# Two attention stages of a hybrid decoder trunk: rotary swap on VectorE, scores on half the partitions, and a new order of VectorE's work in sliding attention

**Profile.** The page is one execution under the profiler, slowest core; times in us unless marked ns, Lnnn a source line. Parts: engine busy times, 40 slices in busy tenths (PEclk is TensorE's granted clock), DMA queues, the critical chain, the costliest instruction groups (busy, mean ns, idle before and its releaser), DMA issues. The chain is left out here.

```text
span 2876.7 us, 29302 instructions
## 1 busy us (share of the span) xinstructions
PE 2606.7 (91%) x10360; PEld 1423.6 (49%) x10360; DVE 791.1 (27%) x1422; ACT 428.6 (15%) x1035; POOL 161.1 (6%) x231
## 2 busy tenths in 40 slices
PE   6999999999994999999994999999997599999993
PEld 4667676644642444444432584764463244444441
DVE  3334252422235111111105251443224411111114
ACT  2122121201310000000001051330121000000001
POOL 0000000000000000000004000000000000000003
PEclk9999999999996999999996999999998699999996
DMA  5010101104225999999984102010003599999996
GB/s 198 23 30 15 37 16 64 36 0 173 89 88 185 400 400 404 403 403 403 403 318 146 31 9 72 10 37 0 30 11 139 193 398 403 403 404 402 403 402 236
DMA packets 203987, 562.20 MB, mean 195 GB/s; under 512 B 33040, under 2 KB 70800, under 8 KB 203792
## 3 DMA queue, kind: packets, MB, share of 16 engines
q1 hardware_dynamic: 181888, 492.59, 44.8%
q0 software_dynamic: 12000, 42.74, 4.2%
q10 hardware_dynamic: 10032, 25.96, 2.3%
HBM read 506.19 MB, written 55.05 MB: 195 GB/s over the span
## 5 line engine op out<-in xcount | busy, mean ns | idle before, releaser
L1661 PE MATMUL pair<-W,yT 128*128 128x512 f32 x1056 | 466.0, 600 | 0.0
L397 PE MATMUL pair<-W,yT 128*128 128x512 f32 x768 | 337.8, 597 | 7.1 <-PEq L92 4.6
L1661 PEld LDWEIGHTS pair<-W,yT 128*128 128x128 f32 x1056 | 199.5, 191 | 241.5 <-issue 239.2
L1674 PE MATMUL pO<-hT,yT 128*64 128x512 f32 x1056 | 235.6, 599 | 12.9 <-ACT yT L1767 11.9
L397 PEld LDWEIGHTS pair<-W,yT 128*128 128x128 f32 x768 | 144.9, 192 | 180.3 <-issue 177.5
L1703 PE MATMUL pair<-W,yT 128*128 128x512 f32 x528 | 232.3, 593 | 0.0
L535 PE MATMUL pU<-hT,W 128*128 128x256 f32 x768 | 174.7, 380 | 6.2 <-ACT raw L626 3.1
L535 PEld LDWEIGHTS pU<-hT,W 128*128 128x128 f32 x768 | 142.5, 190 | 29.3 <-issue 7.3
L1703 PEld LDWEIGHTS pair<-W,yT 128*128 128x128 f32 x528 | 97.7, 190 | 112.1 <-issue 112.1
L1674 PEld LDWEIGHTS pO<-hT,yT 128*64 128x64 f32 x1056 | 75.7, 137 | 151.6 <-issue 151.6
L1808 DVE TENSOR_TENSOR tmp<-probT,pair 128x512 f32<-128x512 f32 x33 | 22.7, 688 | 460.7 <-ACT probT L1746 460.7
(11 more groups left out here) (249 smaller groups left out, 2673.2 us busy)
## 6 DMA issues: line engine op xcount, KB each, us to landing
W<-in_moe_w_gate_up_dram SPq DMA_DIRECT2D x132, 1024.0 KB, 13.4
hT<-in_moe_w_gate_up_dram SPq DMA_DIRECT2D x132, 1024.0 KB, 16.8
W<-in_moe_w_down_dram SPq DMA_DIRECT2D x66, 1024.0 KB
yT<-in_moe_w_down_dram SPq DMA_DIRECT2D x66, 1024.0 KB, 13.7
y_rows<-prob ACTq DMA_DIRECT2D x33, 512.0 KB, 6.7
y_rows<-qk SPq DMA_DIRECT2D x31, 512.0 KB, 14.4
W<-in_hyb_w_in_dram SPq DMA_DIRECT2D x24, 512.0 KB, 3.7
y_rows<-yT ACTq DMA_DIRECT2D x66, 128.0 KB, 6.3
```

The lines of the kernel that those rows point to most:

```text
L397: ins = nc.tensor.matmul((A, B)[c % 2][:, 512 * h:512 * h + 512], yT[:, k, c * P:(c + 1) * P], w_out[:, k, 512 * h:512 * h + 512], start=( ...
L1661: ins = nc.tensor.matmul(A[:, 512 * h:512 * h + 512], xt_l[:, k, :], gu_l[:, k, 512 * h:512 * h + 512], start=(k == 0), stop=(k == KD - 1))
L1674: ins = nc.tensor.matmul(pO[HS * (1 - h):HS * (1 - h) + HS, :], xt_s[:, k, :], gu_s[:, k, 512 * h:512 * h + 512], start=(k == 0), stop=(k ...
```

**Starting point.**

| | us |
|---|---|
| median of 3 runs | 2879.64 (2878.17 to 2880.61) |
| the profiled execution | 2878.55 |
| its span, first to last instruction | 2876.7 |
| hybrid stage, four turns | 68.0 to 561.1 |
| sliding attention, projections of turn 1 | 1562.8 to 1655.9 |
| sliding attention, steps of turn 1 | 1655.9 to 1740.3 |
| sliding attention, turn 2 | 1740.3 to 1914.5 |

**Task.**

```python
# layer 0: hybrid mixer; layer 1: sliding-window attention; both: residual add
# hybrid: p = h @ w_in; 512 channels of gated short convolution, and differential attention:
#   4 heads, each with two 64-wide query/key maps m and one 128-wide value, partial rotary on q, k
s = einsum('bqhmd,bkhmd->bhmqk', qblk, k) * 64**-0.5      # causal
p = softmax(s);  a = p[:, :, 0] - lam * p[:, :, 1];  o = a @ v
# sliding window of 128, 16 query heads, 4 key/value heads of 64, blocks of 128 queries x 256 keys,
# a learned sink per head as one more column of the softmax
pr = softmax(concat([s, sink]))[..., :-1];  o = pr @ v;  out = o @ w_out + b_out
# rotary: only the first 16 of 64 channels of a head turn: x1*c - x2*s, x2*c + x1*s (8 + 8)
# then in each layer: cross-attention into 256 memory tokens, and a hierarchical mixture of experts
```

**Patch.**

- **Rotary swap.** Both `swap_halves` are gone. VectorE permutes partitions within groups of 32 with `stream_shuffle` (raw into tmp; for hybrid keys into qk[:, 2, :]), and the multiply by sin reads that instead of C. rope_step counts four steps per tile.
- **Scores over 64 partitions.** No zeroed key tiles. In hybrid, map 0 takes partitions 0 to 63 of queries and keys, map 1 takes 64 to 127, alternating, masks after both; scores(n) waits once for both exponentials of n-1. In sliding attention, query tile 2g+t holds the four heads of g (partition half u, tile t), so the weight columns are loaded in another order and the bias is rearranged at setup into `win_bias` by four small VectorE instructions instead of one; the keys of g are needed in both halves, and SP copies them with two DMAs (64 partitions x 4 KB each) after the rotary part; scores(0) waits for that. Masks come first, one matmul for two heads.
- **Normalization before the product.** POOL multiplies the probabilities by the reciprocal of the sum (128x1024 per step), turn waits for that, and probabilities have three buffers (the third is `raw`).
- **weigh turned round.** V is stationary (64 columns), the transposed probabilities move (256 columns), into the upper or lower 64 partitions of pO or pU; the result is already transposed. turn_out and the scaling are gone; ScalarE stores from pO or pU.
- **Order.** PE: scores(s+2), weigh(s-1), turn(s). ScalarE: store(s-1), exponentials(s+2). VectorE: maxima(s+2), sum and reciprocal of s+1, and then the whole copy of s.

```diff
-                    nc.vector.tensor_scalar(q_bias[:], q_bias[:], 0.125, None, ALU.mult)
+                    for g in range(2):
+                        for h in range(2):
+                            nc.vector.tensor_scalar(by_tile[64 * h:64 * h + 64, :, g, :],
+                                                    by_head[64 * g:64 * g + 64, :, h, :], 0.125, None, ALU.mult)
...
# hybrid, PE
                     def scores(j, n):
                         w = (n + 1) * P
+                        pe.wait_ge(exped, j * 16 + 2 * n)
+                        for f in range(0, w, 512):
+                            f1 = min(w, f + 512)
+                            for m in range(2):
+                                half = slice(64 * m, 64 * m + 64)
+                                nc.tensor.matmul((A, B)[m][:, f:f1], qk[half, 0, n * P:(n + 1) * P],
+                                                 qk[half, 1, f:f1], start=True, stop=f1 != w)
                         for m in range(2):
-                            pair = (A, B)[m]
-                            pe.wait_ge(exped, j * 16 + 2 * (n - 1) + m + 1)
-                            for f in range(0, w, 512):
-                                f1 = min(w, f + 512)
-                                nc.tensor.matmul(pair[:, f:f1], qk[:, 0, n * P:(n + 1) * P],
-                                                 Kz[m][:, f:f1], start=True, stop=f1 != w)
...
# hybrid, VectorE
+                        for t, turned in ((0, tmp[:, :]), (1, qk[:, 2, :])):
+                            nc.vector.stream_shuffle(turned, raw[:, :], partner).then_inc(rope_step, 1)
...
# sliding attention, SP
+                    def double_keys(j):
+                        sp.wait_ge(rope_step, j * 20 + 20)
+                        sp.dma_start(Kd[0][64:128, :], Kd[0][0:64, :]).then_inc(k_doubled, 16)
+                        sp.dma_start(Kd[1][0:64, :], Kd[1][64:128, :]).then_inc(k_doubled, 16)
# PE
+                        pe.wait_ge(exped, at(j, s - 2))
+                        for u in range(2):
+                            nc.tensor.matmul(SC[s % 2][:, 2 * u:2 * u + 2, 0:w], ident_b[:],
+                                             mask.unsqueeze(1).broadcast_to([P, 2, w]), start=True, stop=False)
+                        for t in range(2):
+                            for u in range(2):
+                                half = slice(64 * u, 64 * u + 64)
+                                ins = nc.tensor.matmul(SC[s % 2][:, 2 * u + t, 0:w],
+                                                       Q[2 * g + t][half, n * P:(n + 1) * P],
+                                                       Kd[g][half, k0:k0 + w], start=False, stop=(t == 1))
...
+                        pe.wait_ge(copied, at(j, s))
+                        pe.wait_ge(o_stored, at(j, s - 2))
+                        for b in range(nb):
+                            for v in range(2):
+                                ins = nc.tensor.matmul(oT[s % 2][64 * v:64 * v + 64, 0:256],
                                                        vv[:, n - nb + 1 + b, 64 * g:64 * g + 64],
+                                                       pT_by_half[:, v, :, b * P:(b + 1) * P],
                                                        start=(b == 0), stop=(b == nb - 1))
...
                         for s in range(NS):
-                            turn(j, s)
                             if s + 2 < NS:
                                 scores(j, s + 2)
                             if s:
-                                turn_out(j, s - 1)
-                            weigh(j, s)
-                        turn_out(j, NS - 1)
+                                weigh(j, s - 1)
+                            turn(j, s)
+                        weigh(j, NS - 1)
# POOL
+                            pool.wait_ge(inverted, at(j, s))
+                            nc.gpsimd.tensor_tensor(PR[s % 3][:, :, 0:w], PR[s % 3][:, :, 0:w],
+                                                    rsum[:, i, :].unsqueeze(2).broadcast_to([P, 4, w]),
+                                                    ALU.mult).then_inc(normed, 1)
# VectorE
+                        reciprocals(j, 0)
                         for s in range(NS):
                             if s + 2 < NS:
                                 maxima(j, s + 2)
+                            if s + 1 < NS:
+                                reciprocals(j, s + 1)
+                            w = width(s)
+                            dve.wait_ge(turned, at(j, s))
+                            dve.wait_ge(weighed, at(j, s - 1))
+                            nc.vector.tensor_copy(pT[:, :, 0:w], cT[:, :, 0:w]).then_inc(copied, 1)
```

More of the change, by code:

```diff
@@ L486, in hybrid @@
             gu = w_out[:, KD - 1, :]
-            Kz = [qk[:, 1, :], qk[:, 2, :]]
+            partner = [i + 8 if i < 8 else i - 8 if i < 16 else i for i in range(32)]
             ofull = tmp[:, :].rearrange("p (n e) -> p n e", n=NB)
@@ L739, in _ @@
[L739 to L746, removed]
@@ L747, in _ @@
-                            ins.then_inc(rope_step, 1)
+                            nc.vector.tensor_tensor(qk[:, t, :], raw[:, :], rope[:, 0, :], ALU.mult).then_inc(rope_step, 1)
+                            dve.wait_ge(rope_step, at + 1)
+                            nc.vector.tensor_tensor(turned, turned, rope[:, 1, :], ALU.mult).then_inc(rope_step, 1)
+                            dve.wait_ge(rope_step, at + 3)
+                            nc.vector.tensor_tensor(qk[:, t, :], qk[:, t, :], turned, ALU.add).then_inc(rope_step, 1)
@@ L843, in window_attention @@
             pT = probT[:, :].rearrange("p (r w) -> p r w", r=4)
+            pT_by_half = probT[:, :].rearrange("p (u v w) -> p v u w", u=2, v=2)
+            oT = [pO, pU]
+            partner = [i + 8 if i < 8 else i - 8 if i < 16 else i for i in range(32)]
             def width(s):
@@ L931, in _ @@
                         pe.wait_ge(exped, j * NS)
-                        pe.wait_ge(copied1, j * NS)
-                        pe.wait_ge(copied0, j * NS)
-                        project(j, 0)
-                        project(j, 1)
-                        for b in range(2, V_):
-                            swap_halves(j, b - 2)
+                        pe.wait_ge(copied, j * NS)
+                        for b in range(V_):
                             project(j, b)
-                        swap_halves(j, 3)
@@ L1003, in _ @@
                         store(j, NS - 1)
+                @block.gpsimd
+                def _(pool):
+                    with pool.Fori(1, 3) as j:
+                        for s in range(NS):
+                            w, i = width(s), s % 2
+                            pool.wait_ge(inverted, at(j, s))
+                            nc.gpsimd.tensor_tensor(PR[s % 3][:, :, 0:w], PR[s % 3][:, :, 0:w],
+                                                    rsum[:, i, :].unsqueeze(2).broadcast_to([P, 4, w]),
+                                                    ALU.mult).then_inc(normed, 1)
                 @block.vector
```

170 lines of the change are left out of this document (60 added, 110 removed).

**Outcome.** New time over old: 0.9672, so faster.

The changed kernel takes 2785.98 us (median, 2783.34 to 2787.97) against 2880.12 us for the kernel before in the same session (2878.17 to 2883.01): a ratio of 0.9672, 95% interval 0.9655 to 0.9689, 94.1 us less. The forecast was 2793 and faster, 7 us above what was measured.

A forecast was written before the change was run, and what follows sets the result against it. PE, busy 91% of the span, was taken to bound both stages. 13.8 + 17.2 + 19.6 + 36 - 0.4 = 86.2 us off 2878.55 gave 2792.3, 2793 as a median; range 2776 to 2836.

The forecast's parts named there:

- Swaps: Both stages: swaps leave PE for a hidden VectorE shuffle, gaining 13.8 us in hybrid and 17.2 us in sliding attention.
- Hybrid: Hybrid stage: 33.4 us less, from removed swaps (13.8) and score products on half the rows (4.9 a turn, 19.6).
- Row halves: Scores of both stages: two matmuls in different row halves run together, taking half the time; bounds no gain and half.
- Switches: PE's tiling mode changes: 0.1 us each, three a sliding step (0.3); at 0.27 the sum shrinks by some 13 us.
- POOL: Sliding attention step: POOL's multiply of the probabilities by the reciprocal takes 2.2 us, bounds 0.95 and 2.9.
- the rule (4.8 + POOL)/2: Sliding attention step: period T set by VectorE's order and POOL's time; 3.5 us at 2.2, 3.85 at 2.9.
- the ring: Sliding attention steps: reciprocal, POOL's multiply, turn and copy form a chain allowing T of 3.5 us; T taken as 3.6.
- Attention parts: Sliding attention from the end of V: 61.9 us instead of 80.4, a gain of 18 a turn, 36 in all.
- Rival 1: Scores: row halves do not run together, sliding step 4.25 us, hybrid scores lose about 4; 2833 us, chance 0.15.
- Rival 2: Sliding steps: first form, POOL binds at 2.9 us, 2801 (chance 0.13); second, VectorE's short operations wait for POOL, 2806 (0.04).
- Rival 3: Both stages: less lost at switches and fill, T 3.45 and hybrid steps with 1 us each; 2783 us, chance 0.1.
- Rival 4: Attention parts: granted clock falls to half, making the kernel slower than before; 2879 us or more, chance 0.03.

**Why the prediction was right, step by step.**

- **Swaps.** Forecast 17.2 us in sliding attention; the projections went from 93.1 and 93.1 to 85.6 and 83.1, 17.5 in all. That the sum fits so well is in part luck: the two turns gained 7.5 and 10.0 us where 8.6 each was forecast, with the granted clock at 0.98 and 0.98 before and 0.97 and 1.00 after. The shuffle takes 1.31 us, one pass, near the lower bound of 1.22 to 2.44, and scores(0) did not wait for the key copies. The chain of the keys, from ScalarE's start to the last add, took 8.75 us (1602.28 to 1611.03); the forecast has 8.6, though its terms add up to 8.5.
- **Hybrid.** Forecast 33.4, measured 34.0. The part from the first score to the transposes that end the turn went from 68.02 to 63.09 us in turn 3, 4.93 against a forecast of 4.9. Step n=7 went from 9.44 to 8.62 (0.82; forecast 0.85), n=6 from 8.68 to 7.82 (0.86; forecast 0.9), and the idle time before turn(7) is released by the combine, as was forecast from the earlier trace rows. The smaller widths fit less well than the sum: 256, 384 and 512 gained 0.2, 0.4 and 0.6 us (forecast 0.3, 0.5, 0.7), and the first step, forecast as a loss of 0.1, gained 0.3, since two waits of 0.16 us are gone; these misses cancel.
- **Row halves.** They run two at a time, as the earlier trace rows had shown of column halves. The run on one half prices it in sliding attention: 0.86 us a step and 32 us in the total, part of which is clock. In the hybrid stage no run isolates it; the 2.04 us of n=7, for 3.6, are what the rows show.
- **Switches.** Mis-sized. The step's work by the spacing of records is 0.89 + 0.43 + 0.87 + 0.87 = 3.06 us and the period is 3.53, which leaves 0.47 for three switches, not 0.3. In the single records that excess lies where the form changes and in the spacing just behind: 0.31 us from the last mask to the first score and 0.32 to the second pair, where 0.216 is usual.
- **POOL.** Mis-sized: 1.89 us, not 2.2. By the rule (4.8 + POOL)/2 the ring would allow 3.35 us, under PE's 3.53. So what binds is PE and not the ring of POOL and VectorE that gave 3.5 to 3.6 in the forecast. Here the mechanism of the forecast was wrong and its number right: POOL was put too high and PE's work too low (3.36), the two errors nearly cancel, and T came out at 3.53 for 3.6 by luck. The rule itself holds where POOL is made slower (3.85 measured, 3.9 by the rule).
- **Attention parts.** Forecast 36, measured 21.8 and 19.2 (84.4 to 62.6, 82.0 to 62.8), 41 in all. The largest part of the miss is the sentence "The turnaround of the loop stays (about 4 us)": 3.8 of the 4.9 us are that gap, and the run with a longer body shows what it depends on. The remaining 1.1 us is in turn 2. The shorter period brings 0.8 us a turn, and the last steps and the end take 0.3 to 0.4 more than forecast. The start, up to the third copy, was forecast at 14.0 us and took 14.6 in turn 1 and 13.3 in turn 2. In turn 1 the first steps have waits of 0.46 and 1.60 us and records at half clock.

PE's timeline at the start of the steps shows these: scores(2) take 1.87 us where later ones take 1.13.

```profile
1617.68 0.39 PE L876 MATMUL pair<-mask_b,ident_b 128*128 128x256 bf16 x2 [0.46 <-DVE val L1032]
...
1620.32 0.60 PE L876 MATMUL pair<-mask_b,ident_b 128*128 128x512 bf16 x2 [1.60 <-ACT prob L940]
1620.85 1.87 PE L881 MATMUL pair<-W,qk 64*128 64x256 f32 x8
```

- **The rivals.** Rival 1 (2833) is out: records start in pairs. Rival 2 (2801, 2806) doesn't occur at 1.89 us; at 3.0 us its first form does, at 2797.1. The hold on VectorE's small operations is real, but in the changed order the minimum starts well after POOL has ended (1644.16 against 1643.26), so it costs nothing in the full steps. Rival 3 (2783) is nearest in the total, for another reason than its own: switches cost more, not less. Rival 4 shows only in the fills (granted clock 0.91 in 1620 to 1640 us, 1.00 behind).
- **Not explained.** Cross-attention and experts are 3.0 us longer, start and rest 2.7 shorter. The same code runs there. The start and the rest of the kernel before lie within the spread of the other profiles (66.1 to 68.4 and 958.3 to 962.5 us); cross-attention and experts took 1000.3 us before, and 1001.1 to 1004.8 in every profile with either part of the change, so something of these 3.0 us may be an effect. Its cause is open.

**What to carry to other kernels.**

When an engine's work is cut, write down the ring of every other engine with its period: here a reciprocal put ahead of the copy is worth 36 us and the maxima ahead of it another 50, at the same instructions. GpSimd's multiply cost nothing here as long as no VectorE operation with two SBUF inputs fell into it and its ring stayed under PE's period, so it was well placed between the reciprocal and the next maximum's end. A gap marked "issue" at a loop's branch can be a cost of the length of the loop's code: this one went when the body got shorter and came back when it was made longer.

**What was not expected of the hardware.**

- PE started products of one row half ahead of earlier ones in the program that wait for the other half: issued as lower, lower, upper, upper, they start in lower-upper pairs 13 ns apart and cost what they cost in alternating order (2786.5 against 2786.0 us). The Trainium skill ("PSUM — Partial Sum Buffer", Engine vs sequencer instructions) says that matmuls start and complete in program order; of starts in different row halves, this trace says otherwise.
- A semaphore increment on PE's own queue costs 0.11 us (6.4 us for 60).
- GpSimd multiplies 128x1024 fp32 by a broadcast factor in 1.89 us and 128x512 in 1.04, about one and a half times VectorE's time of a pass (1.23 and 0.69).
- The same eight transposes took 1.09 us and, after PE had idled up to 2.6 us a step, 1.97: steps with waits cost a second time by the clock (0.82 over 1620 to 1720 us, 1.00 in the full steps of the changed kernel).
